# A trunk kernel on eight cores: one tile of latent and f columns per k with matmuls of 336 columns, and the broadcast of the bounds held until x has landed

## The chip, the cores and the metric

The kernel runs on the 8 cores of one Trainium2 chip. Each core is a program of its own engines: TensorE (PE, matrix products into PSUM), VectorE (DVE), ScalarE (ACT), GpSimd (POOL) and SyncE (SP, which issues most transfers). The cores don't talk to each other; core c works on one of two request groups and one chunk of 128 tokens of it. The metric is the device time of the slowest core in microseconds, lower is better.

## The reference

An encoder trunk of one layer for two groups of 512 tokens, in 32-bit floating point. What matters here:

```python
h = rmsnorm(x, norm_mix_pre)                  # x: 512 x 1024
z = h @ w_in                                  # splits into cq 256, ckv 128, kr 32, hq, hff, hfb, hi, hg 512 each
a = rmsnorm(mla(cq, ckv, kr, ...), att_out_norm)   # 8 heads, softmax over all 512 tokens
r = hgrn2(hq, hff, hfb, hi, hg, lb_fwd, lb_bwd, hg_out_norm)  # f = lb + (1 - lb) * sigmoid(hf), both directions
x = x + rmsnorm(concatenate([a, r]) @ w_o, norm_mix_post)
x = x + rmsnorm(square(relu(rmsnorm(x, norm_mlp_pre) @ w_up)) @ w_down, norm_mlp_post)
x = x + rmsnorm((p @ w_ple) * sigmoid(x @ w_ple_gate), norm_ple)
```

The bounds `lb` come from a softmax over a single layer, less its first entry.

## The kernel before

**Stages.** Every weight matrix is cut into tiles of 128 x 1024 numbers (512 KB) and streamed in order by SP into buffers `raw`. ScalarE copies each tile, rounded, into `high` (L592), VectorE makes `low` = raw - high (L845), and TensorE runs three matmuls per product: high x hh, low x hh, high x hl (L1126, L1128, L1130, "passes"). `hh` and `hl` are the high and low parts of the transposed x (`xt`), made per k (128 of the 1024 rows) by ScalarE (L614) and VectorE (L872). Four pairs of high and low are kept, so `high` of tile n waits until TensorE has used tile n - 4. `busy_work` matmuls (WARMING of them, L1292) fill TensorE before the first data are there.

**Stage one** computes the latent columns (160 for all four token chunks, 416 for chunk 0: `lat`, banks 0 to 3) and the f columns (512 for three chunks: `f`, banks 4 to 6). A lat tile holds two k side by side (2 x 416), an f tile too (2 x 512). Per k and pass that is one matmul of 416 columns, three of 160 and three of 512. The first lat tile and the first f tile are loaded, split and used in halves (`half`, L607 and L867), so that TensorE can start on k = 0 (L1138, `first_rows`). Then come g (chunk 0), h, q, hg and v.

**Around it.** `x_sq`: ScalarE squares xt, VectorE adds the squares up (L880); `x_sum`: eight small matmuls by a column of 1/1024 (L1300); `x_root`: VectorE adds EPS, GpSimd takes the root (L548), which gives `rstd_x`. `lat_read` and `sig` read the banks with it. `lat_root` (L505, L507) gives the latent rows' own norm, `lat_norm` applies it, and `lat_turn` transposes the result on TensorE (L1247). `bounds` makes the hgrn bounds: a 4 KB load (`lb_small`), exponential on ScalarE (L620), three steps on VectorE, then on GpSimd's queue a store to memory (L529) and the broadcast of 512 KB to all partitions (L531, tile `lb`). `spread` (L535 to L542) prepares the bounds on GpSimd, after `x_root` in its program. `p_turn` transposes the softmax's numerators `prob`; `value` are the v matmuls in pieces. The last stage is `gate`: its 1024 columns are read in three pieces (512, 256, 256).

**Order.** A list of steps, `schedule()` with the string MIDDLE, is written out by hand; each engine walks through it and runs its own share of each step, in order. Semaphores do the rest. SP's order of loads is that of TILES, with `xt` of k + 1 ahead of tile k + 1.

## Time and profile before

| | us |
|---|---|
| median of 3 runs (lowest, highest) | 272.17 (271.57, 273.63) |
| the profiled execution | 275.37 |
| its span, on the slowest core (core 4) | 273.5 |
| spans of the eight cores, 0 to 7 | 271.5, 270.0, 268.7, 271.0, 273.5, 268.2, 267.3, 268.4 |
| busy on core 4: PE, DVE, ACT, POOL | 258.6, 212.3, 187.3, 36.2 |

The profile is one execution; its span is what the rows count from, and 1.87 us lie around it. PEclk in the views is the TensorE clock that was granted, 1.00 for 2.4 GHz. Busy time of TensorE is modelled, so the starts of matmuls tell more than their durations.

### The profile page before, as it was taken

What the parts mean: (1) busy time and instruction counts of PE and PEld (TensorE: products, weight loads), DVE (VectorE), ACT (ScalarE), POOL (GpSimd) and SP (SyncE); (2) the same over time, 40 slices, a digit from 0 to 9 for tenths busy, and PEclk for the clock granted to TensorE, in tenths of its full rate; (3) what the DMA queues carried; (4) which work ended last, traced back from release to release, by engine and by line L of the source; (5) the groups of instructions that cost most, each with busy time, mean ns of one, the idle gap of its engine ahead of it and who ended that gap; (6) DMA issues with size and microseconds to landing.
All of it is one profiled execution on the core that took longest, in us unless ns stands there. A gap on an engine that the chain in (4) does not pass through costs nothing. (4 is left out here: it accounts for less than half of the span.)

```text
span 273.5 us, 3603 instructions; the slowest of 8 cores (267.3 to 273.5 us)
## 1 busy us (share of the span) xinstructions
PE 258.6 (95%) x1240; PEld 206.5 (75%) x1240; DVE 212.3 (78%) x271; ACT 187.3 (68%) x283; POOL 36.2 (13%) x47
## 2 busy tenths in 40 slices
PE   7889789999999999999999999999999999999990
PEld 6768688866577688889887768888888887888760
DVE  0665942789999956564799997989898989887963
ACT  2574924979489643452778898897889778774861
POOL 1100057201016000000030013030303000001002
PEclk9999959999999999999999999999999999999997
DMA  6999998598478306656259949999999999997002
GB/s 144 284 294 257 331 300 262 166 265 312 152 257 244 149 0 188 217 233 231 78 169 282 385 96 300 325 314 352 326 337 345 324 266 343 338 339 311 1 1 77
DMA packets 20050, 65.60 MB, mean 240 GB/s; under 512 B 2368, under 2 KB 3264, under 8 KB 20032
## 3 DMA queue, kind: packets, MB, share of 16 engines
q1 hardware_dynamic: 18272, 61.43, 68.9%
q10 hardware_dynamic: 1440, 3.28, 4.0%
q0 software_dynamic: 320, 0.66, 1.4%
q8 instruction: 10, 0.16, 0.3%
q14 instruction: 8, 0.07, 0.1%
HBM read 64.31 MB, written 0.53 MB: 237 GB/s over the span
## 5 line engine op out<-in xcount | busy, mean ns | idle before, releaser
L845 DVE TENSOR_TENSOR low<-raw,high 128x1024 fp32r<-128x1024 f32 (+2 forms) x110 | 132.1, 1229 | 23.8 <-ACT high L592 23.7
L592 ACT ACTIVATE high<-raw 128x1024 fp32r<-128x1024 f32 (+2 forms) x110 | 112.5, 1048 | 28.5 <-PE ps L1130 22.1
L1126 PE MATMUL ps<-high,hh 128*128 128x512 f32 (+2 forms) x116 | 49.4, 426 | 1.5 <-DVE low L845 1.5
L1128 PE MATMUL ps<-low,hh 128*128 128x512 f32 (+2 forms) x116 | 43.9, 379 | 0.0
L1130 PE MATMUL ps<-high,hl 128*128 128x512 f32 (+2 forms) x116 | 43.8, 378 | 0.0
L1126 PEld LDWEIGHTS ps<-high,hh 128*128 128x128 f32 x116 | 22.8, 196 | 8.1 <-DVE low L845 4.0
L1128 PEld LDWEIGHTS ps<-low,hh 128*128 128x128 f32 x116 | 22.8, 197 | 4.3 <-issue 1.4
L1130 PEld LDWEIGHTS ps<-high,hl 128*128 128x128 f32 x116 | 22.6, 195 | 4.1
L1130 PE MATMUL ps<-high,u_low 128*128 128x512 f32 x64 | 25.5, 398 | 0.0
L1126 PE MATMUL ps<-high,u_high 128*128 128x512 f32 x64 | 25.3, 396 | 0.0
L1128 PE MATMUL ps<-low,u_high 128*128 128x512 f32 x64 | 25.2, 394 | 0.0
L1126 PE MATMUL ps<-high,b_high 128*128 128x512 f32 x64 | 20.9, 407 | 0.5 <-DVE low L845 0.5
L1128 PE MATMUL ps<-low,b_high 128*128 128x512 f32 x64 | 20.2, 396 | 0.0
L1130 PE MATMUL ps<-high,b_low 128*128 128x512 f32 x64 | 20.1, 395 | 0.0
L1128 PEld LDWEIGHTS ps<-low,u_high 128*128 128x128 f32 x64 | 12.0, 188 | 3.0
L1130 PEld LDWEIGHTS ps<-high,b_low 128*128 128x128 f32 x64 | 12.0, 188 | 2.9
L1128 PEld LDWEIGHTS ps<-low,b_high 128*128 128x128 f32 x64 | 12.0, 188 | 2.9
L1130 PEld LDWEIGHTS ps<-high,u_low 128*128 128x128 f32 x64 | 12.0, 188 | 2.8
L1126 PEld LDWEIGHTS ps<-high,u_high 128*128 128x128 f32 x64 | 12.0, 188 | 2.8
L1126 PEld LDWEIGHTS ps<-high,b_high 128*128 128x128 f32 x64 | 11.3, 188 | 3.6 <-DVE low L845 1.3
L581 POOL TENSOR_TENSOR u_row<-rl 128x512 f32<-128x512 f32 x8 | 8.7, 1108 | 34.0 <-ACT rl L813 34.0
L688 ACT ACTIVATE prob<-ps,neg_max 128x512 f32<-128x512 f32 x8 | 5.5, 687 | 9.0 <-DVE neg_max L950 8.9
(218 smaller groups left out, 400.7 us busy)
## 6 DMA issues: line engine op xcount, KB each, us to landing
raw<-in_w_stream SPq DMA_DIRECT2D x105, 512.0 KB, 9.4
xt<-in_x_t SPq DMA_DIRECT2D x7, 256.0 KB, 11.3
gains<-in_gain_rows ACTq DMA_DIRECT2D x3, 512.0 KB, 5.9
raw<-in_w_stream SPq DMA_DIRECT2D x3, 416.0 KB, 12.3
w_q<-in_w_uq SPq DMA_DIRECT2D x1, 768.0 KB, 12.5
lb<-lb_kept POOLq DMA_DIRECT2D x1, 512.0 KB, 10.5
w_kv<-in_w_ukv SPq DMA_DIRECT2D x1, 512.0 KB, 13.7
k_t<-kr_t ACTq DMA_DIRECT2D x1, 512.0 KB, 8.8
```

Of the source, the lines that this page charges most:

```text
L581: pool.tensor_tensor(u_row[:, c % 2, :], rl[:, c % 2, :], rl[:, c % 2, :], ALU.mult).then_inc(u_made, 1)
L592: act.activation(high[n % PAIRS][:, cols], raw[slot][:, cols], ACT.Copy).then_inc(high_made, 1)
L688: act.activation(prob[:, h % 2, :], ps[:, h % 2, :], ACT.Exp, bias=small["neg_max"][:, h:h + 1], accum_out=small["p_sum"][:, h:h + 1]).the ...
L845: dve.tensor_tensor(low[n % PAIRS][:, cols], raw[raw_slot(n)[0]][:, cols], high[n % PAIRS][:, cols].bitcast(F32), ALU.subtract).then_inc(l ...
L1126: pe.matmul(out, act_high, w_high[:, cols], start=start, stop=False)
L1128: pe.matmul(out, act_high, w_low[:, cols], start=False, stop=False)
L1130: last = pe.matmul(out, act_low, w_high[:, cols], start=False, stop=stop)
```

## The change

It does five things.

- Stage one: the tiles lat and f give way to one tile `both` per k: 416 latent and 512 f columns, loaded by two transfers (lat, then f). Two of the four chunks (1 and 2) now take 160 latent columns and 176 f columns in one matmul of 336, into banks 1 and 2, and the other 336 f columns into banks 5 and 6. Per k and pass: one matmul of 416, one of 160, four of 336, one of 512. In k = 0, which comes in halves, two of 176 columns stand beside it.
- The start: x of k = 0 is split ahead of the first halves; `bounds` stands behind x of k = 1 and its `x_sq`, and its 4 KB load behind ScalarE's first table load; WARMING falls from 22 to 18. The first f half is loaded by SP and no longer by ScalarE's queue.
- The broadcast of the bounds waits until the last xt has landed (on GpSimd, ahead of the transfer).
- `x_sq` steps stand closer to their x, and `x_sum` between the two parts of k = 6 (before: behind six k).
- Behind it: `value.1.7` ahead of `p_turn.0`; the cq transposes into bank 3 for bank 2; `sig` of chunks 1 and 2 in two pieces each; the last 512 gate columns in matmuls of 256, so that piece 1 can be read before piece 2 is done; and GpSimd's sums of the last norm (`root_of_parts`) go to VectorE (`gate_sum`).

```diff
-WARMING = 22
+WARMING = 18
...
+COUNT["both"] = KD
+KINDS = ["both", "g", "h", "q", "hg", "v", "wo", "ple", "up", "down", "gate"]
+TILES = [(k, j) for k in KINDS for j in range(COUNT[k])]
 NT = len(TILES)
...
+OWN_LAT = LAT + Q_LORA
+BOTH = OWN_LAT + BANK
+SIDE = (LAT + BANK) // 2
+LAT_AT = (0, SIDE - LAT, SIDE - LAT, 0)
+SIG_DONE = {0: 1, 1: 3, 2: 5, 4: 6, 3: 7}
 RAW = 7
...
+    def both(*ks):
+
+        for k in ks:
+            s.extend([("use", k, (None, 0)), ("use", k, (None, 1))])
+
+    s += [("xs", 0), ("half", 0), ("half", 1), ("xs", 1), ("x_sq", 0), ("bounds",)]
     split(1)
     both(0)
     s.append(("xs", 2))
     split(2)
-    s.append(("xs", 3))
+    both(1)
+    s += [("xs", 3), ("x_sq", 1)]
     split(3)
-    both(1)
-    s += [("xs", 4), ("x_sq", 0)]
+    both(2)
+    s += [("xs", 4), ("x_sq", 2)]
     split(4)
-    s += [("xs", 5), ("x_sq", 1)]
+    both(3)
+    s += [("xs", 5), ("x_sq", 3), ("x_sq", 4)]
     split(5)
-    s += [("xs", 6), ("x_sq", 2)]
+    both(4)
+    s += [("xs", 6), ("x_sq", 5)]
     split(6)
-    s += [("xs", 7), ("x_sq", 3), ("x_sq", 4)]
+    both(5)
+    s += [("xs", 7), ("x_sq", 6)]
     split(7)
-    s += [("x_sq", 5), ("x_sq", 6), ("x_sq", 7)]
-    both(2)
-    s.append(("x_sum",))
+    s += [("x_sq", 7), ("use", 6, (None, 0)), ("x_sum",), ("use", 6, (None, 1))]
+    both(7)
     split(8)
     s.append(("x_root",))
     split(9)
-    s.append(("spread",))
-    s.append(("sig_table",))
-    both(3)
+    s += [("spread",), ("sig_table",)]
...
+                if kind == "both":
+                    done = half_loaded if n == 0 else (raw_loaded[slot], raw_loaded[slot])
+                    row, first = divmod(j, 2)
+                    lat = w_stream[STREAM_AT["lat"] + row, :, first * OWN_LAT:(first + 1) * OWN_LAT]
+                    f = w_stream[STREAM_AT["f"] + row, :, first * BANK:(first + 1) * BANK]
+                    sp.dma_start(raw[slot][:, BANK:BOTH], lat).then_inc(done[0], 16)
+                    sp.dma_start(raw[slot][:, 0:BANK], f).then_inc(done[1], 16)
...
                     pool.wait_ge(lb_stored, 16)
+                    pool.wait_ge(x_loaded[KD - 1], 16)
                     pool.dma_start(lb[:, 0:2, :], lb_kept.unsqueeze(0).to_broadcast([P, 2, BANK])).then_inc(lb_spread, 16)
...
-            act.dma_start(raw[1][:, 0:BANK], w_stream[STREAM_AT["f"], :, 0:BANK]).then_inc(half_loaded[1], 16)
-            act.dma_start(lb_small[:, :], hg_lb.rearrange("d (a b) -> (d a) b", b=64)).then_inc(lb_loaded, 16)
             act.wait_ge(filled, 3)
             act.activation(one_col[:, :], minus_half[:, 0:1], ACT.Exp)
+            act.dma_start(lb_small[:, :], hg_lb.rearrange("d (a b) -> (d a) b", b=64)).then_inc(lb_loaded, 16)
...
-                    act.wait_ge(used, END["lat"])
+                    act.wait_ge(lat_done, 1)
...
+                    if u in (1, 2):
+                        act.activation(decay[:, u, SIDE:BANK], ps[:, u, 0:SIDE - LAT], ACT.Sigmoid,
+                                       scale=rstd_x[:, t:t + 1]).then_inc(sig_made, 1)
+                        act.activation(decay[:, u, 0:SIDE], ps[:, DECAY_BANK[u], 0:SIDE], ACT.Sigmoid,
+                                       scale=rstd_x[:, t:t + 1]).then_inc(sig_made, 1)
...
+                elif kind == "gate_sum":
+                    i, = args
+                    total = small["ssq_n"][:, 4:5]
+                    dve.wait_ge(gate_squared, i + 1)
+                    if i > 1:
+                        dve.wait_ge(n_eps, 2)
+                    dve.tensor_scalar(total, total, small["ssq_n"][:, 4 + i:5 + i], EPS if i == 1 else 0.0, ALU.add,
+                                      ALU.add).then_inc(n_eps, 1)
...
+            def both_rows(k, part, wh, wl):
+
+                if k == 0 and part == 0:
+                    return first_rows(wh, wl)
+                if part == 0:
+                    pe.wait_ge(x_low_made, k + 1)
+                    groups = [(0, 0, BANK, OWN_LAT), (3, 3, BANK, LAT), (1, 1, SIDE, SIDE), (2, 2, SIDE, SIDE)]
+                else:
+                    groups = [(0, 4, 0, BANK), (1, 5, 0, SIDE), (2, 6, 0, SIDE)]
+                    if k == 0:
+                        groups += [(t, t, SIDE, SIDE - LAT) for t in (1, 2)]
+                for t, bank, first, n in groups:
+                    rows = slice(t * P, (t + 1) * P)
+                    last = passes([(ps[:, bank, 0:n], slice(first, first + n))], hh[:, k, rows], hl[:, k, rows], wh, wl,
+                                  k == 0 and first != SIDE, k == KD - 1)
+                if part == 0 and k == KD - 1:
+                    last.then_inc(lat_done, 1)
+                return last
+
...
+                    if c == 0:
+                        last = by_columns(ps[:, GATE_BANKS[0], :], a_high, a_low, pair, KD // 2, wh, wl)
+                    else:
+                        width = BANK // 2
+                        for q in range(2):
+                            for i in range(2):
+                                k = 2 * pair + i
+                                first = i * BANK + q * width
+                                last = passes([(ps[:, GATE_BANKS[1 + q], 0:width], slice(first, first + width))],
+                                              a_high[:, k, :], a_low[:, k, :], wh, wl, k == 0, k == KD - 1)
+                            if q == 0 and pair == KD // 2 - 1:
+                                last.then_inc(gate_quarter, 1)
```

The fences below show, at three places, how the order of instructions changes.

TensorE, stage one. Before, behind k = 0 (`high_49` and `high_50` are the first pairs of lat and f): k = 1 takes the second half of the same lat pair.

```order
L1126 MATMUL ps<-high_49,hh 128x416 [waits x_low_made,low_made]
L1128 MATMUL ps<-low_53,hh 128x416
L1130 MATMUL ps<-high_49,hl 128x416
L1126 MATMUL ps<-high_49,hh 128x160
L1128 MATMUL ps<-low_53,hh 128x160
L1130 MATMUL ps<-high_49,hl 128x160
```

And with the change, from the last matmuls of k = 0 to the start of k = 1:

```order
L1162 MATMUL ps<-high_49,hh 128x176
L1164 MATMUL ps<-low_53,hh 128x176
L1166 MATMUL ps<-high_49,hl 128x176
L1162 MATMUL ps<-high_50,hh 128x416 [waits x_low_made,low_made]
L1164 MATMUL ps<-low_54,hh 128x416
L1166 MATMUL ps<-high_50,hl 128x416
L1162 MATMUL ps<-high_50,hh 128x160
L1164 MATMUL ps<-low_54,hh 128x160
L1166 MATMUL ps<-high_50,hl 128x160
L1162 MATMUL ps<-high_50,hh 128x336
```

What moved: k = 1 now reads the second pair, `high_50`, where it read `high_49`, and 336 columns stand where 160 stood.

ScalarE, the start. Before (`raw_62` and `raw_63` are the first lat and f tiles):

```order
L607 ACTIVATE high_49<-raw_62 128x416 [waits half_loaded0,dma_columns]
L620 ACTIVATE lb_small<-lb_small 16x64 [waits lb_step]
L614 ACTIVATE hh<-xt,columns_sb 128x512 [waits x_loaded0]
L607 ACTIVATE high_50<-raw_63 128x512 [waits half_loaded1]
L592 ACTIVATE high_49<-raw_62 128x416 [waits raw_loaded0]
L614 ACTIVATE hh<-xt,columns_sb 128x512 [waits x_loaded1]
L592 ACTIVATE high_50<-raw_63 128x512 [waits raw_loaded1]
```

With the change (`raw_62` and `raw_63` are the tiles of k = 0 and k = 1):

```order
L633 ACTIVATE hh<-xt,columns_sb 128x512 [waits x_loaded0,dma_columns]
L626 ACTIVATE high_49<-raw_62 128x416 [waits half_loaded0]
L626 ACTIVATE high_49<-raw_62 128x512 [waits half_loaded1]
L633 ACTIVATE hh<-xt,columns_sb 128x512 [waits x_loaded1]
L636 ACTIVATE x_square<-xt 128x512
L639 ACTIVATE lb_small<-lb_small 16x64 [waits lb_step]
L612 ACTIVATE high_50<-raw_63 128x928 [waits raw_loaded1]
```

What moved: the exponential of the bounds (`lb_small`) went from ahead of the first hh to ahead of the tile of k = 1, which is one operation of 928 columns.

TensorE, at x_sum, with the change (before, L1300 stood behind the f matmuls of the sixth k and ahead of the lat matmuls of the seventh):

```order
L1162 MATMUL ps<-high_51,hh 128x336
L1164 MATMUL ps<-low_55,hh 128x336
L1166 MATMUL ps<-high_51,hl 128x336
L1359 MATMUL ps<-mean_col,x_square 128x1 [waits x_added]
L1359 MATMUL ps<-mean_col,x_square 128x1 x3
L1162 MATMUL ps<-high_51,hh 128x512 [waits low_made]
```

What moved: x_sum went half a k later, into the middle of the seventh k.

## Rows read from the trace of the kernel before

**Rows 1.** The spans of the cores, with the mean granted TensorE clock.

```profile
core 4: 273.5 us, clock 0.982
...
core 6: 267.3 us, clock 0.992
```

**Rows 2.** Timeline, where lat_turn starts, cores 4 and 6: start us, duration, what.

```profile
53.56 0.60 PE L1247 MATMUL ps<-columns_sb,ckv_n 128*128 128x128 f32 x4
...
47.54 0.60 PE L1247 MATMUL ps<-columns_sb,ckv_n 128*128 128x128 f32 x4
```

**Rows 3.** The same view at x_sum, cores 3, 4, 5: [idle before it].

```profile
34.09 1.05 PE L1300 MATMUL ps<-mean_col,x_square 128*128 128x1 f32 x8 [2.16 <-DVE x_square L880]
...
35.08 1.87 PE L1300 MATMUL ps<-mean_col,x_square 128*128 128x1 f32 x8 [2.51 <-DVE x_square L880]
...
33.00 1.05 PE L1300 MATMUL ps<-mean_col,x_square 128*128 128x1 f32 x8 [0.75 <-DVE x_square L880]
```

**Rows 4.** Stretches, cores 4, 4, 3, 5: busy; then PEclk, DMA share.

```profile
30.00:40.00 10.00, 7.49 (x34) 6.69 (x34) 7.15 (x10) 6.12 (x9) 2.75 (x2) 0.75 1.00 310
...
40.00:50.00 10.00, 10.00 (x46) 8.33 (x46) 3.30 (x6) 5.33 (x18) 6.01 (x7) 0.91 0.77 239
...
30.00:40.00 10.00, 7.84 (x37) 6.57 (x36) 6.24 (x8) 5.40 (x8) 4.56 (x4) 0.83 1.01 314
...
30.00:40.00 10.00, 9.25 (x55) 7.94 (x55) 5.17 (x7) 5.01 (x7) 5.65 (x4) 1.00 1.01 324
```

**Rows 5.** Timeline of core 6, TensorE in the last k of stage one.

```profile
36.84 0.35 PE L1126 MATMUL ps<-high,hh 128*128 128x416 f32 x1
...
37.49 0.27 PE L1128 MATMUL ps<-low,hh 128*128 128x160 f32 x1
...
37.60 0.27 PE L1130 MATMUL ps<-high,hl 128*128 128x160 f32 x1
...
38.66 0.39 PE L1128 MATMUL ps<-low,hh 128*128 128x512 f32 x1
...
40.53 0.40 PE L1126 MATMUL ps<-high,hh 128*128 128x512 f32 x1
```

**Rows 6.** Timeline of core 4, the start.

```profile
1.38 6.63 PE L1292 MATMUL ps<-busy_work 128*128 128x512 f32 x22 [1.38 <-POOL busy_work L523]
...
7.68 0.26 ACT L620 ACTIVATE lb_small<-lb_small 16x64 f32<-16x64 f32 x1 [1.52 <-DVE lb_small L858]
...
8.69 0.73 PE L1138 MATMUL ps<-high,hh 128*128 128x416 f32 x4 [0.69 <-ACT hh L614]
...
12.59 0.63 ACT L592 ACTIVATE high<-raw 128x512 fp32r<-128x512 f32 x1 [2.35 <-DMA raw<-in_w_stream]
```

**Rows 7.** Groups of core 4, 0 to 60 us: busy, mean ns | idle.

```profile
L592 ACT ACTIVATE high<-raw 128x1024 fp32r<-128x1024 f32 x12 | 12.6, 1058 | 11.3 <-PE ps L1130 8.5 <-DMA raw<-in_w_stream 2.8
...
L845 DVE TENSOR_TENSOR low<-raw,high 128x1024 fp32r<-128x1024 f32 x11 | 13.4, 1221 | 11.4 <-ACT high L592 11.4
```

**Rows 8.** Core 4: timeline of ScalarE; then GpSimd's DMA queue, 15.6 to 26.4 us.

```profile
26.54 0.73 ACT L614 ACTIVATE hh<-xt,columns_sb 128x512 fp32r<-128x512 f32 x1 [2.17 <-DMA xt<-in_x_t]
...
q0 software_dynamic: 144, 0.52, 26.9%
...
lb<-lb_kept POOLq DMA_DIRECT2D x1, 512.0 KB, 10.5
```

**Rows 9.** Timeline of core 4, GpSimd: x_root, and lat_root after spread.

```profile
37.23 1.96 POOL L548 TENSOR_TENSOR rstd_x<-ssq_x,minus_half 128x4 f32<-128x4 f32 x1 [20.97 <-DVE ssq_x L883]
...
49.83 0.25 POOL L505 TENSOR_SCALAR ssq_lat<-ssq_lat 128x5 f32<-128x5 f32 x1 [3.81 <-ACT front_junk L634]
```

**Rows 10.** Waits of TensorE, core 4, 60 to 110 us: total, times, longest.

```profile
PE ps L1247 <- ACT prob L688: 0.5, 1, 0.5
```

**Rows 11.** Timeline of core 4, the end.

```profile
266.14 0.66 ACT L829 ACTIVATE gate<-ps 128x256 f32<-128x256 f32 x2 [1.08 <-PE ps L1130]
...
268.32 0.29 POOL L517 TENSOR_SCALAR ssq_n<-ssq_n 128x1 f32<-128x1 f32 x1 [0.17 <-POOL ssq_n L517]
```

More of the change, by code:

```diff
@@ L173, in use @@
         s.append(("use", n, None))
-    def both(j):
-        for i in range(2):
-            s.extend([("use", 2 * j, (None, i)), ("use", 2 * j + 1, (None, i))])
-    s += [("half", 0), ("bounds",), ("xs", 0), ("half", 1)]
-    split(0)
-    s.append(("xs", 1))
+    def both(*ks):
+        for k in ks:
+            s.extend([("use", k, (None, 0)), ("use", k, (None, 1))])
+    s += [("xs", 0), ("half", 0), ("half", 1), ("xs", 1), ("x_sq", 0), ("bounds",)]
     split(1)
@@ L1170, in front @@
                     if k == 0 and kind == "q":
[L1171 removed]
+                        pe.wait_ge(cq_t_made, 2)
                     if k == 0 and kind == "h":
```

112 lines of the change are left out of this document (55 added, 57 removed).

## The prediction

> **What bounds the kernel now.** I read four views: the spans of the cores, the timeline of TensorE, its stretches with the granted clock, and the landings of the early transfers. The spans differ by 6.2 us, core 4 against core 6 [rows 1]. The timeline says where: lat_turn starts at 53.56 us on core 4 and at 47.54 us on core 6, and from there both need the same 219.9 and 219.8 us to their ends [rows 1, 2]. So whatever separates the cores lies before lat_turn; behind it TensorE is never long idle, and time saved ahead of it should pass to the end one for one.
>
> Before lat_turn, core 4 waits 2.51 us at x_sum for the sum of squares, core 3 2.16 us, core 5 0.75 us [rows 3]. The longer waits are paid twice. On core 4 the granted clock is 0.75 and 0.91 in the next two stretches of 10 us, on core 3 0.83 in one, on core 5 it stays 1.00 [rows 4]. That is 3.4 us of clock lost on core 4 (0.25 and 0.09 of 10 us) and 1.7 us on core 3. The x_sum rows show it too: eight small matmuls take 1.87 us on core 4, at the lower level of 1.2 GHz, against 1.05 us [rows 3].
>
> **Matmuls of 336 columns.** In the last k of stage one, a matmul of 160 columns starts 0.11 us after the one before (37.49 to 37.60), one of 512 takes 0.234 us (38.66 to 40.53 is eight of them), and a whole k takes 3.69 us [rows 5]. By columns, 160 would be worth 0.073 us, so each is 0.035 to 0.037 us dearer than its columns. The change keeps seven matmuls per pass and the same 2432 columns, but has one of 160 columns where there were three; 336 columns come to 0.153 us by the 512 row, above the 0.11 us floor. Two short ones less, in three passes: 0.21 us per k, so 3.48 us. The first k gets two more matmuls per pass (176 columns, at the floor) and gives 0.17 us back. Sum over eight k: 1.3 us less work. The two new shapes have no row; bounds are zero saved and 2.0 us saved (if 336 columns ran at 0.14 us).
>
> Here a rule speaks against the change. The Trainium skill (TensorE: Matmul & The Clock Gate, Back-to-back issue gap) gives a warm gap of N/2.4 + 2.5 ns, linear in columns, so equal columns and equal count would save nothing. The rows disagree: 0.11 us for 160 columns where it says 0.069. The same page's LDWEIGHTS section, P/1.2, or 107 ns for 128 columns, is what the 0.11 us resembles.
>
> **The start.** TensorE now fills until 8.01 us and starts the first real matmul at 8.69 us, released by hh [rows 6]. ScalarE reaches hh only after the exponential of the bounds at 7.68 us, for which it had idled 1.52 us [rows 6]. The change puts hh and the first halves ahead of it; the fill, shorter by four matmuls of 0.23 us, ends at 7.1 us and becomes the later of the two. The first k is 1.7 us of latent rows and 2.3 us of f, so it is done at about 11.2 to 11.6 us.
>
> Then comes a **new wait**, and I think it decides. Before, the second k could start on the second half of the latent tile, which lay there early. Now k = 1 needs a whole tile of 928 columns, latent and f together. It stands behind the same bytes (x0, x1, two latent pieces, two f pieces: 1440 KB) as the f half that ScalarE got at 12.59 us after 2.35 us of idling [rows 6]. ScalarE then needs 0.98 us and VectorE 1.13 us, from 1.058 and 1.221 us for 1024 columns [rows 7] less the missing 96, and 0.1 us for two hand-overs: k = 1 starts at 14.85 us. TensorE waits 3.3 to 3.6 us. Queued behind that wait are all its later matmuls; the exponential of the bounds, now ahead of this tile on ScalarE, waits for a 4 KB load issued some 2 us later than now; done at 7.94 us now [rows 6], it should be done by 11.5 us and hide behind the transfer.
>
> From there nothing should stop stage one. A k takes TensorE 3.48 us, while ScalarE and VectorE kept up with 3.69 us idling between tiles, and the transfers run ahead: seven k and x_sum (0.81) give 14.85 + 24.4 + 0.8 = 40.0 us for the end of stage one, at full clock. A wait of 3.3 us is longer than both that lowered the clock [rows 3, 4], so 1.7 us of clock, as on core 3, or 3.4, as on core 4, goes with it. I take 1.7: six cores had a wait of 1.4 to 2.5 us in the front, four of them lost 1.7 us (core 3 is their row) and two 3.4 (core 4 is theirs); both ends stay in the range. Stage one ends at 41.7 us, and with the 7.0 us of g and h matmuls ahead of lat_turn (40.53 to 47.54 on core 6 [rows 2, 5]) lat_turn starts at 48.7 us, 4.9 us earlier than now on core 4. The other cores start k = 1 earlier, so 41.7 us is also the maximum. A core like core 6 gains little or nothing: it has no long wait to lose.
>
> **The broadcast of the bounds.** On core 4 ScalarE idled 2.17 us for x6, until 26.54 us; the broadcast, 0.52 MB, had 26.9% of the sixteen DMA engines over 10.8 us, or 2.9 us of all of them, just then [rows 8]. Held until x has landed, it lets x7 land about 2.9 us earlier. With x_sum now near 35 us, x7 and its squares are done long before, so the 2.51 us wait goes; what is late next is the k = 1 tile above. The cost: GpSimd is held at the broadcast, and behind it stand x_root, spread and lat_root. It lands 10.5 us after its issue now [rows 8], so for an issue at 24 to 25 us at about 35 us, while spread can start at about 39 us: hidden, by some 4 us. But x_sum now stands 5.9 us ahead of the end of stage one, where it stood 8.3 us ahead; GpSimd's chain of 8.8 us from x_root to the end of spread (37.23 us to 49.83 less 3.81 us of idling [rows 9]) then ends about 4 us after stage one, and lat_root, which now starts 3.3 us after it (49.83 less 46.56, which is lat_turn less 7.0), is late by 0.7 us, or 1.4 us where lat_done releases lat_read sooner. Its slack to lat_turn should about absorb that. I put 0.3 us on the path (bounds 0 and 1.0).
>
> **The small edits.** value.1.7 is moved ahead of p_turn.0: 0.7 us of matmuls cover the 0.5 us wait for prob [rows 10], so 0.5 us less (bounds 0 and 0.5). ScalarE's two more sigmoid pieces cost it about 0.35 us each, where it waits for TensorE anyway: nothing. At the end, the sigmoid of piece 1 starts before the last 0.7 us of matmuls, so 0.33 of the 0.66 us pair leaves the path; one of GpSimd's two sums moves ahead and the other goes to VectorE, 0.29 us and its 0.17 us idling replaced by about 0.1 [rows 11]: 0.8 us less with the square that now starts earlier. The 48 matmuls of 256 columns cost 0.117 us each against 0.234, or 0.1 us more in all (bounds 0 and 0.4).
>
> **The sum,** against the profiled execution (275.37 us, of which 273.5 are the span and 1.87 lie around it): 48.7 + 219.9 - 0.5 - 0.8 + 0.1 + 0.3 = 267.7 us of span, 269.6 us. That execution lies 3.2 us over the median of the runs shown, 272.17, since core 4's waits were long in it. In the median run the slowest lat_turn was near 50.4 us (272.17 - 1.87 - 219.9). The new wait is there in every run, so I give 269.6 us for the median too: 1% under it.
>
> **Rivals.**
> First, the clock stays down longer after the new wait, 3.4 us as on core 4 [rows 4]: 271.3 us. For it speaks that the new wait would be the longest of all; against, that core 3 lost half of that at 2.16 us.
> Second, the tile of k = 1 is early enough, so that the wait is under about 1 us, as the 0.75 us of core 5 that left the clock alone [rows 3, 4]. Without clock loss 267.9 us, with the tile 1 us earlier 266.9 us. For it: half the queue's early work, a f half on ScalarE's queue, is gone. Against: the bytes ahead are the same.
> Third, slower: the held broadcast comes late. It decides once it lands after 39 us; from there every us moves spread, lat_root and lat_turn by one, and 2 us of waiting there adds 1.7 us of clock. Landing at 42 us gives 269.6 + 3.0 + 1.7 = 274.3 us, and with the first rival 276.0 us. For it: 10.5 us of landing is already long, and w_q, w_kv and g's tiles are in the queue. Against: 14 us lie between issue and need.
> Fourth, the change doesn't free x_sum: the sum is still late, because x comes late for another reason than the broadcast. Then 2.5 + 3.4 us stay, 275 us. Against it: x_sum is asked for only near 35 us.
> Fifth, a short matmul costs here no more than its columns, because another wait fills its place, and the shapes save nothing: 1.3 us are missing, 270.9 us. The 0.11 us [rows 5] speak against it. It is what the linear gap of the Trainium skill's page (TensorE: Matmul & The Clock Gate, Back-to-back issue gap) would make of this change.
>
> **Chances and range.** Forecast 0.50, longer clock loss 0.21, early tile 0.18, late broadcast 0.04, x_sum still late 0.03, no gain from the shapes 0.04. Eight in ten: from the early tile with some of its 266.9 left out, 267.4 us, to the longer clock loss with 1 us of late lat_root, 272.2 us. A difference of 1% (2.7 us) is about what a measurement of this kernel can tell from none. Under 269.45 us lie the early tile and somewhat under half of the forecast: 0.40. Over 274.9 us: 0.04. Within 1%: 0.56.
>
> **What would show it.** Right: no idle at x_sum; an idle of 2 to 3.5 us of TensorE before the first 416-column matmul of k = 1, put down to VectorE's low; a granted clock under 1 in 10 to 20 us; lat_turn at 47 to 50 us on all cores and within 3 us of each other; 336-column matmuls 0.15 us apart; the broadcast landing before 39 us. Wrong: the tile of k = 1 landing at 10 us, or a wait at lat_turn. All of it fails if the 219.9 us behind lat_turn are not constant once the front is shorter.

## The result, and the profile after

The change made the kernel slower: 288.67 us median (287.71 to 291.17, five runs) against 272.17 us (271.57 to 273.67) in the same comparison, a ratio of 1.0589 [1.0539, 1.0639]. The prediction was 269.6 us with a range of 267.4 to 272.2 us, and 0.04 for slower.

The profiled execution took 287.71 us. Spans of the cores, with the mean granted TensorE clock; they answer to [rows 1], where it was 0.98 and 0.99:

```profile
core 0: 285.5 us, clock 0.885
core 1: 285.6 us, clock 0.890
...
core 3: 282.5 us, clock 0.891
core 4: 284.3 us, clock 0.887
...
die 0 (median of its cores): 284.9 us, clock 0.890
die 1 (median of its cores): 284.3 us, clock 0.887
```

All eight cores lost a tenth of their clock. The page of the profile says where; in this line the span is cut into 40 slices, a digit for each. The kernel before has 9 in every slice from the seventh to the last but one.

```profile
PEclk9999999988888888888888888888888999999998
```

Stretches of core 4: busy and instructions of PE, PEld, DVE, ACT, POOL, then PEclk, DMA share, GB/s.

```profile
56.00:58.00 2.00, 2.00 (x7) 1.19 (x6) 1.97 (x6) 2.00 (x4) 0.00 (x0) 0.87 1.06 307
58.00:60.00 2.00, 2.00 (x7) 1.28 (x6) 2.00 (x4) 2.00 (x4) 0.00 (x0) 0.81 1.00 335
...
60.00:200.00 140.00, 139.46 (x633) 114.59 (x633) 105.63 (x141) 87.63 (x140) 17.45 (x20) 0.81 0.69 209
...
216.00:218.00 2.00, 2.00 (x10) 1.65 (x9) 0.66 (x1) 2.00 (x4) 1.38 (x2) 0.88 1.01 322
218.00:220.00 2.00, 2.00 (x10) 1.58 (x9) 1.90 (x2) 1.97 (x3) 0.66 (x1) 1.00 0.97 299
```

The clock falls between 56 and 59 us, depending on the core, and comes back between 217 and 219 us, on all cores of both dies; each core is without it for about 160 us. 0.81 is neither of the two levels of [rows 4] (1.2 and 2.4 GHz): it is steady, and TensorE is busy all the while. What it costs stands in the starts of the 512-column matmuls (pairs of them, core 4, before and then after):

```profile
180.13 0.62 PE L1130 MATMUL ps<-high,b_low 128*128 128x512 f32 x2
180.60 0.63 PE L1126 MATMUL ps<-high,b_high 128*128 128x512 f32 x2
```

```profile
180.45 0.69 PE L1164 MATMUL ps<-low,b_high 128*128 128x512 f32 x2
180.98 0.69 PE L1166 MATMUL ps<-high,b_low 128*128 128x512 f32 x2
```

0.265 us for one, where it was 0.235: 13% more. Over the 160 us that is 18 us, and 18 us is what core 4 lost behind lat_turn (284.3 less 46.76 is 237.5 us, against 219.9). The Trainium skill (TensorE: Matmul & The Clock Gate, Seeing it yourself) names such a state, a peak-current limiter that takes a whole die to 13/16 of the clock once three cores of it run dense matmuls. The 0.81 agrees. The rest does not: eight cores ran dense matmuls in the kernel before too, at 1.00, and most falls here took only two or six cores.

A run counts as **fallen** here when it took 284 us or more (none lies between 277.9 and 284.0 us), which is when the mean granted clock of two or more of its cores lies under 0.95; all five runs of the changed kernel fell, three on all eight cores and two on six.

The front itself got shorter, as meant. The timeline of core 4 at lat_turn (start, duration, [idle before]); it answers to [rows 2], 53.56 us:

```profile
44.67 0.39 PE L1166 MATMUL ps<-high,hl 128*128 128x512 f32 x1
46.76 0.63 PE L1306 MATMUL ps<-columns_sb,ckv_n 128*128 128x128 f32 x4 [1.70 <-DVE ckv_n L929]
```

lat_turn starts at 45.4 to 47.9 us on the eight cores, and there is no wait at x_sum any more [rows 3]. But TensorE now waits at lat_turn, 0.7 us on core 3 and 1.7 to 1.8 us on the other seven. The reason is on GpSimd (core 0), whose chain from x_root to lat_root has no idle time left in it but 0.43 us for the broadcast; it answers to [rows 9], where 3.81 us were idle ahead of lat_root:

```profile
35.07 1.05 POOL L553 TENSOR_SCALAR lb_rest<-lb 128x1024 f32<-128x1024 f32 x1 [0.43 <-DMA lb<-lb_kept]
36.11 2.53 POOL L554 TENSOR_SCALAR lb<-lb,columns_sb 128x512 f32<-128x512 f32 x1
...
43.09 0.66 POOL L560 DMA_DIRECT2D tri<-in_masks  x1
43.82 0.25 POOL L522 TENSOR_SCALAR ssq_lat<-ssq_lat 128x5 f32<-128x5 f32 x1
44.16 1.21 POOL L524 TENSOR_TENSOR rstd_lat<-ssq_lat,minus_half 128x5 f32<-128x5 f32 x1
```

### The profile page after: what moved, and what is told of

Its sections match the earlier page's. It is cut to its first block, busy times and chain, and to the rows that moved or that the text cites. A ratio compares the mean times of both kernels' runs of the same rounds, so it can differ in the third digit from the quotient of the medians.

```text
span 285.6 us, 3663 instructions; the slowest of 8 cores (282.5 to 285.6 us)
## 1 busy us (share of the span) xinstructions
PE 273.0 (96%) x1266; PEld 225.2 (79%) x1266; DVE 214.8 (75%) x272; ACT 189.5 (66%) x284; POOL 37.1 (13%) x45
## 4 chain that ended last, share of the span: by engine, by line
PE 73%; issue 9%; POOL 5%; SPq 4%; DMA 4%; DVE 2%; ACT 0%; DVEq 0%; POOLq 0%
PE ps L1162 18%; PE ps L1166 17%; PE ps L1164 17%; PE ps L1306 4%; DMA xt<-in_x_t 4%; PE ps L1408 3%; PE ps L1418 3%; PE ps L1452 3%; SPq L491 2%; PE ps L1394 1%; PE ps L1392 1%; SPq L490 1%; SPq L499 1%; DVE low L873 1%; PE ps L1434 1%
## 5 line engine op out<-in xcount | busy, mean ns | idle before, releaser
L873 DVE TENSOR_TENSOR low<-raw,high 128x1024 fp32r<-128x1024 f32 (+1 forms) x109 | 132.9, 1243 | 19.5 <-ACT high L612 18.6
L612 ACT ACTIVATE high<-raw 128x1024 fp32r<-128x1024 f32 (+1 forms) x109 | 113.4, 1055 | 26.1 <-PE ps L1166 20.6
L1162 PE MATMUL ps<-high,hh 128*128 128x512 f32 (+4 forms) x118 | 51.1, 433 | 2.0 <-DVE low L873 1.9
L1164 PE MATMUL ps<-low,hh 128*128 128x512 f32 (+4 forms) x118 | 44.7, 379 | 0.0
L1166 PE MATMUL ps<-high,hl 128*128 128x512 f32 (+4 forms) x118 | 44.6, 378 | 0.0
L1162 PE MATMUL ps<-high,b_high 128*128 128x512 f32 x64 | 23.1, 446 | 0.5 <-DVE b_low L1113 0.4
L1166 PE MATMUL ps<-high,b_low 128*128 128x512 f32 x64 | 22.3, 433 | 0.0
L1164 PE MATMUL ps<-low,b_high 128*128 128x512 f32 x64 | 22.3, 433 | 0.0
L1164 PEld LDWEIGHTS ps<-low,b_high 128*128 128x128 f32 x64 | 14.0, 219 | 2.8
L978 DVE TENSOR_REDUCE neg_max<-ps 128x1 f32<-128x512 f32 x8 | 5.5, 688 | 13.1 <-PE ps L1408 13.1
```

Of the source, the lines that this page charges most:

```text
L612: act.activation(high[n % PAIRS][:, cols], raw[slot][:, cols], ACT.Copy).then_inc(high_made, 1)
L873: dve.tensor_tensor(low[n % PAIRS][:, cols], raw[raw_slot(n)[0]][:, cols], high[n % PAIRS][:, cols].bitcast(F32), ALU.subtract).then_inc(l ...
L978: dve.tensor_reduce(small["neg_max"][:, h:h + 1], ps[:, h % 2, :], AX.X, ALU.max, negate=True).then_inc(max_made, 1)
L1162: pe.matmul(out, act_high, w_high[:, cols], start=start, stop=False)
L1164: pe.matmul(out, act_high, w_low[:, cols], start=False, stop=False)
L1166: last = pe.matmul(out, act_low, w_high[:, cols], start=False, stop=stop)
```

## The experiments

The ratios of this table compare the runs that kept the full clock, and the falls are counted beside them. The kernel before ran beside every variant on the same chip: e1 to e4 on one chip, c1 to c4 on a second, d1 to d4 on a third, f1 to f4 on a fourth, g1 and g2 on a fifth.

| kernel | TensorE waits at lat_turn, us | fallen, of runs | full-clock ratio to before |
|---|---|---|---|
| before (all comparisons) | none | 3 of 114 | 1 |
| after (first comparison, c1) | 0.7 to 1.8, 0.7 to 3.4 | 5 of 5, 8 of 13 | 0.996 [0.992, 1.000] |
| e4_no_hold | 0.4 to 1.7 | 3 of 5 | 0.988 [0.979, 0.996] |
| c3_split336 | 1.7 | 2 of 6 | 1.010 [1.004, 1.017] |
| c2_zero_hl | 0.7 to 3.1 | 2 of 12 | 0.998 [0.995, 1.001] |
| d4_zero_lows | 0.7 to 3.1 | 4 of 12 | 0.999 [0.995, 1.002] |
| d2_before_wait | 0.7 to 1.4 | 5 of 14 | 1.005 [1.002, 1.008] |
| d3_wait_back | 1.3 to 1.5 | 6 of 13 | 0.992 [0.989, 0.995] |
| g1_aligned_wait | 1.3 | 8 of 8 | none at full clock |
| e1_before_hold | none | 0 of 4 | 0.988 [0.982, 0.995] |
| e2_pause | none to 0.4 | 0 of 10 | 0.998 [0.995, 1.001] |
| e3_shapes | 0.4 | 1 of 10 | 0.993 [0.990, 0.997] |
| c4_lat_root_first | none | 1 of 6 | 0.988 [0.983, 0.993] |
| d1_copy_first | none | 2 of 9 | 0.993 [0.990, 0.996] |
| f1_aligned | none | 0 of 6 | 0.992 [0.989, 0.995] |
| f2_aligned_pause | none | 2 of 12 | 1.004 [1.001, 1.007] |
| f3_hold_tail | none | 0 of 6 | 0.990 [0.987, 0.993] |
| f4_before_aligned | none | 1 of 12 | 0.997 [0.995, 1.000] |
| g2_wait_at_g | none | 1 of 7 | 1.008 [1.004, 1.012] |

The waits are those of the profiled run. With a wait of 0.7 us or more on some core, 43 of 88 runs fell; with none or 0.4 us, 8 of 82 of the variants and 3 of 114 of the kernel before.

Two things in the clocks of the fallen runs sharpen this. First, cores fall in **pairs**: 0 and 1, 2 and 3, 4 and 5, 6 and 7 have either both a mean clock under 0.95 or both over it, in every run here; in 38 of the 51 fallen runs of the changed kernel and the variants, one pair of a die fell and the other didn't. Second, there are **two kinds** of falls. In the mild one (284.1 to 291.6 us) the fallen cores have a mean clock of 0.88 to 0.89. In the deep one (295.0 to 305.6 us) all four cores of one die fall, and the lowest has 0.81 to 0.83. All three falls of the kernel before were deep, and so were 5 of 170 runs of the others, at about the same rate. The mild falls make the difference: 40 of 88 runs with the wait, 6 of 82 without, none of 114 of the kernel before. Every profiled fall is a mild one; what the deep one looks like inside, no trace shows.

**Which part.** Four kernels, planned before it was seen that the fall is a matter of odds.

```diff
                     pool.wait_ge(lb_stored, 16)
+                    pool.wait_ge(x_loaded[KD - 1], 16)
```

> The kernel before with one line of the change: GpSimd holds the broadcast of the bounds until the last xt has landed. It takes the wait at x_sum away and nothing else. Theory A (the granted clock falls to 0.81 because TensorE has worked through the front without a pause of 2 us at 30 to 40 us, on all cores): the pause goes here too, so the clock falls to 0.81 near 56 us and the time is 284 to 292 us. Theory B (it is the new tiling or another edit, not the missing pause): clock 1.00 behind the front and 268 to 271 us. Theory C (it is the hold itself, by what it does to the transfers): 284 to 292 us as with A; the run without the hold tells A from C.

270.78 us (269.37 to 271.66), ratio 0.988. The clock stayed up in all four runs although no core had a pause at x_sum. That speaks against theory A and the hold (C), as far as four runs can; f3 below, with the same hold and no pause either, adds six more without a fall. By itself the hold gives 1.2%.

```diff
                     last.then_inc(x_summed, 1)
+                    pe.wait_ge(x_rstd, 1)
```

> The changed kernel, and TensorE waits behind x_sum until the root of x is there: a pause of 2 to 5 us near 32 us, which before lay there by itself. It costs the pause and 1.7 to 3.4 us of clock. Theory A: no 0.81 behind it, 270 to 275 us. Theories B and C: 0.81 stays from 56 us on, and the pause comes on top: 290 to 296 us.

273.25 us (271.39 to 274.76), none fallen. By itself this spoke for theory A. But the pause also moves TensorE behind GpSimd's chain, and the wait at lat_turn is gone on seven cores (0.4 us on the eighth): two things changed at once.

```diff
-                    groups = [(0, 0, BANK, OWN_LAT), (3, 3, BANK, LAT), (1, 1, SIDE, SIDE), (2, 2, SIDE, SIDE)]
+                    groups = [(0, 0, BANK, OWN_LAT), (1, 1, BANK, LAT), (2, 2, BANK, LAT), (3, 3, BANK, LAT)]
...
-                    groups = [(0, 4, 0, BANK), (1, 5, 0, SIDE), (2, 6, 0, SIDE)]
+                    groups = [(0, 4, 0, BANK), (1, 5, 0, BANK), (2, 6, 0, BANK)]
```

> The changed kernel with the column shapes of before (160 and 512, no 336), one tile per k still. Theory B (tiling): the clock stays at 1.00 behind the front and the time is 268 to 272 us. Theories A and C: 0.81 stays, and 1.3 us of lost saving on top: 288 to 292 us.

271.77 us, one run of ten at 300.95. (With the shapes went their banks and the sigmoid in two pieces.) It looked like theory B; but stage one is longer here, and the wait at lat_turn shrinks from 1.7 to 0.4 us as well. The one fall is of the deep kind.

```diff
-                    pool.wait_ge(x_loaded[KD - 1], 16)
```

> The changed kernel without the hold of the broadcast. Theory C (the hold): clock 1.00, 268 to 272 us. Theory A: x comes late again only if the broadcast's bytes delay it by more than the 5.9 us that x_sum now stands ahead of the end of stage one allow; x_sum waits under 1 us, the clock falls to 0.81 all the same, 286 to 291 us. Theory B: as A.

Three runs at 287 to 288 us and two at 270.3 and 270.6: the first sight of both kinds of run in one kernel.

**Odds, data, density.** The changed kernel again:

> The changed kernel, unaltered, once more beside the others. The first four experiments showed that the fall of the granted clock to 0.81 comes in some runs of a kernel and not in others (twice in 48 runs of three variants and the kernel before; three times in five without the hold). Theory D (the fall is a matter of odds, which the denser stage one raises): most runs at 286 to 291 us, but perhaps some at 268 to 271 us. If it was a matter of the one chip or hour, all runs come to 268 to 271 us.

Eight of 13 fell (284.4 to 295.0 us), five came to 271.5 to 273.3 us. So at the full clock the change is worth 0.4%, with an interval that reaches none (0.992 to 1.000), and what made it slower is how often the clock falls.

```diff
-                    dve.scalar_tensor_tensor(hl[:, k, :], xt[:, k, :], col(C_MIX + k), hh[:, k, :].bitcast(F32),
+                    dve.scalar_tensor_tensor(hl[:, k, :], hh[:, k, :].bitcast(F32), 1.0, hh[:, k, :].bitcast(F32),
```

> The changed kernel with hl made as hh less hh, so that it is all zeros: the correction by the low part of x is left out of the result. Every instruction, its shape and its time stay; a third of the matmuls of stage one and of g, h, q, hg and v now multiply zeros. Theory E (the fall answers to what the matmuls draw, so to the data too): all runs at 268 to 271 us. If it answers to the instruction stream alone (how densely matmuls stand): most runs at 286 to 291 us as the control.

Two of 12 fell. Fewer than the control, but not none; d4 below doubles the dose.

```diff
-                    groups = [(0, 0, BANK, OWN_LAT), (3, 3, BANK, LAT), (1, 1, SIDE, SIDE), (2, 2, SIDE, SIDE)]
+                    groups = [(0, 0, BANK, OWN_LAT), (3, 3, BANK, LAT)]
+                    for t in (1, 2):
+                        groups += [(t, t, SIDE, SIDE - LAT), (t, t, BANK, LAT)]
...
+                    at = SIDE - LAT if first == BANK and t in (1, 2) else 0
```

> The changed kernel with the 336-column matmuls on the latent side of k = 1 to 7 cut in two, 176 and 160 columns: same banks, same reads by ScalarE, same columns, but two short matmuls where one stood, each 0.11 us where 0.153 us did for both: 0.067 us more, twelve... six times in each pass-set of k, so 0.4 us per k and 2.8 us in all. Theory F (how densely columns follow each other in stage one decides): no fall to 0.81, or rarely, and 271 to 273 us. Rival (the banks, the two-piece sigmoid or another edit decides, not the density): falls as often as the control, 289 to 293 us.

276.8 us median and two of six fallen, the full-clock ones 4.7 us over those of c1 by their medians: a thinner stage one didn't prevent the fall. The wait at lat_turn is still there (1.7 us).

```diff
                 elif kind == "lat_root":
                     root(rstd_lat[:, :], small["ssq_lat"][:, :], lat_squared, CHUNKS + 1, lat_eps, lat_rstd)
+                    pool.tensor_scalar(lb[:, 2, :], lb[:, 0, :], col(C_SEL), None, ALU.mult).then_inc(lb_step, 1)
...
+                    pool.dma_start(tri[:, 0:M_SELECTED, :], masks[:, 3 * LEVEL_JOBS:, :]).then_inc(tri_loaded, 16)
```

(The lines moved are the last four operations of spread and the tri load; they stood ahead of x_root's branch in the program text and ran behind x_root.)

> The changed kernel with four of the five operations of spread and the tri load moved behind lat_root on GpSimd. It should take the new wait of 1.7 us at lat_turn away (rstd_lat comes some 4 us earlier). In runs at full clock that is worth 1.0 to 1.7 us: 267 to 269.5 us. Theory F: a front without that wait is denser still, so the clock falls at least as often as in the control. Rival (the wait at lat_turn is what brings the fall, by what follows it on all cores at once): no fall, 267 to 270 us in nearly all runs.

269.71 us median, ratio 0.988, one of six fallen. lat_turn starts at 44.5 to 47.4 us without a wait. The densest front so far fell least: theory F was in doubt, as far as six runs can tell.

**The wait at lat_turn.**

Against c4:

```diff
-    ... sig.1 high.h2 lat_turn kr_copy lat_copy low.h2 ...
+    ... sig.1 lat_turn kr_copy lat_copy high.h2 low.h2 ...
```

> The variant with lat_root ahead of spread, and lat_turn with ScalarE's two copies of it moved ahead of high.h2, for whose tile ScalarE waited 2.4 to 3.4 us while TensorE waited up to 2.8 us for the copies. So far the clock fell to 0.81 in 18 of 29 runs of variants in which TensorE waits 0.7 to 1.7 us for ckv_n at lat_turn (full data), and in 4 of 77 runs of those in which it waits 0 to 0.4 us there. Theory G (that wait, at the same place on all cores within 2 us, is what brings the fall): this one has none, so at most 1 run in 6 falls, and the others come to 268 to 269.5 us. Theory F (a denser front, whatever waits it has): this is the densest of all, so more than half of the runs fall, to 283 to 288 us.

Two of nine, against "at most one in six": near G, far from F. At full clock 270.5 to 272.8 us, no better than c4: TensorE, ahead of everybody now, waits for k_t (0.6 us on core 0) and for a tile (2.8 us) instead.

```diff
                 elif kind == "lat_root":
+                    pool.wait_ge(lat_squared, CHUNKS + 1)
+                    for i in (3, 4):
+                        pool.tensor_scalar(x_square[:, i, :], lb[:, 1, :], -1.0, 1.0, ALU.mult, ALU.add).then_inc(waste, 1)
```

> The kernel before, with two more operations of GpSimd (1.5 us each) ahead of lat_root, into a buffer that nobody reads: TensorE should wait 1.5 to 2 us for ckv_n at lat_turn, as in the changed kernel; the tiling, the pauses ahead of x_sum and all else stay. Theory G: the clock falls in more than a third of the runs, to 288 to 302 us; the others come to 273.5 to 276 us. Theory F: no more falls than the kernel before (2 of 47).

Five of 14 fell, 289.3 to 301.2 us, and none of the 32 runs of the kernel before beside them. Two GpSimd operations whose output nobody reads do to the kernel before what the whole change did, if less often; four of the five falls are mild, the kind that the kernel before didn't show in 114 runs. The profiled run shows a die that fell beside one that didn't:

```profile
core 4: 286.6 us, clock 0.888
...
die 0 (median of its cores): 269.7 us, clock 0.991
die 1 (median of its cores): 286.6 us, clock 0.888
```

and the fall on core 4, some 6 us behind the restart:

```profile
48.78 0.63 PE L1251 MATMUL ps<-columns_sb,ckv_n 128*128 128x128 f32 x4 [0.74 <-DVE ckv_n L905]
```

```profile
54.00:56.00 2.00, 2.00 (x9) 1.46 (x8) 1.60 (x3) 1.45 (x3) 0.00 (x0) 0.91 0.98 196
56.00:58.00 2.00, 2.00 (x5) 0.89 (x4) 1.10 (x2) 0.64 (x2) 0.00 (x0) 0.81 1.04 280
```

The cores of the fallen die started lat_turn at 48.3 to 49.9 us, those of the other at 48.4 to 51.4 us, two of them having waited 2 us at x_sum.

The same two operations in c4 (the wait is put down to cq there, which is made right behind ckv_n):

> The variant with lat_root ahead of spread, and the same two added operations of GpSimd ahead of lat_root: the wait of about 1.7 us at lat_turn comes back, by another way than in the changed kernel. Theory G: the clock falls in more than half of the runs again (13 of 18 in the changed kernel), to 284 to 290 us. Rival (what GpSimd does beside TensorE at 40 to 50 us, or chance, made the variant fall in only 1 run of 6): 1 in 6 again, the rest at 270 to 272 us.

Six of 13, against one of six (c4) and two of nine (d1) without: it points the same way, but counts as small as these don't prove it by themselves.

```diff
-                dve.tensor_tensor(low[n % PAIRS][:, cols], raw[raw_slot(n)[0]][:, cols],
+                dve.tensor_tensor(low[n % PAIRS][:, cols], high[n % PAIRS][:, cols].bitcast(F32),
...
-                    dve.tensor_tensor(low[0][:, cols], raw[0][:, cols], high[0][:, cols].bitcast(F32),
+                    dve.tensor_tensor(low[0][:, cols], high[0][:, cols].bitcast(F32), high[0][:, cols].bitcast(F32),
...
-                    dve.scalar_tensor_tensor(hl[:, k, :], xt[:, k, :], col(C_MIX + k), hh[:, k, :].bitcast(F32),
+                    dve.scalar_tensor_tensor(hl[:, k, :], hh[:, k, :].bitcast(F32), 1.0, hh[:, k, :].bitcast(F32),
```

> The changed kernel with hl and every low of a weight made as zeros (high less high): the corrections by low parts are left out of the result; instructions, shapes and times stay, and in stage one two matmuls of three multiply zeros. With hl alone zero the clock fell in 2 of 12 runs, against 8 of 13 of the control beside it. Theory E (the fall answers to what the matmuls draw): no run falls, all at 270.5 to 273 us, though the wait of 1.7 us at lat_turn is there. If the data don't matter: more than half of the runs at 284 to 290 us.

Four of 12: theory E fell as it was put. With c2, 6 of 24 against 13 of 18 with full data: the data may change the odds, but zeros in two of three matmuls of stage one don't prevent the fall. (The Trainium skill, TensorE: Matmul & The Clock Gate, Seeing it yourself, says that zeroed inputs run unthrottled; inputs zero throughout weren't tried here.)

**In step or not.** The profiled dies that fell had all their cores at lat_turn within 1.6 us, but for one within 2.5 us. That is not enough for a fall: in the profiled run of c3, which kept its clock, the cores of die 0 came within 1.6 us as well, each behind a wait of 1.7 us. So the cores were brought closer by a longer fill. The first kernel is d1 with it.

```diff
-WARMING = 18
+WARMING = 34
```

> The variant without a wait at lat_turn (lat_root ahead of spread, the copies ahead of high.h2), with 34 fill matmuls for 18: stage one starts 3.7 us later, when the tile of k = 1 has landed on nearly every core, so that the wait for it, 0.2 to 2.8 us and different on each core, goes and the cores of a die reach lat_turn within about 1 us. Cost 1 to 3 us on the slowest core: 271 to 274 us at full clock. Theory H (a die falls when its four cores run in step): more than half of the runs fall, to 284 to 290 us, without any wait at lat_turn. Theory G (the wait at lat_turn alone): as the variant itself, 2 of 9 or fewer.

None of six fell, 270.6 to 271.2 us. All eight cores start lat_turn within 0.9 us. Theory H, put as "in step is enough", is wrong.

e2_pause with the longer fill:

```diff
-WARMING = 18
+WARMING = 34
```

> The changed kernel with the pause of 2.3 us behind x_sum, and 34 fill matmuls for 18, so that the pauses of all cores lie within about 1 us. Without the longer fill it fell in none of 10 runs; its cores were up to 4 us apart. Theory H (in step): it falls now, in more than a third of the runs. Theory A (a pause in the middle of the front keeps the clock up): none or one, at 274 to 278 us.

Two of 12, at 291.6 and 305.6 us. That is under the third of theory H and over theory A's none or one, and isn't a test of step: in the profiled run the pause cost the cores different amounts of clock and they came to lat_turn 3.6 us apart.

The kernel before with it:

```diff
-WARMING = 22
+WARMING = 38
```

> The kernel before with 38 fill matmuls for 22, and nothing else: 3.7 us later start, and the early waits for hh gone; the waits at x_sum shrink as the transfers gain 3.7 us on TensorE. At full clock 272 to 275 us. Theory H: its cores are in step now, so the clock falls in a quarter of the runs or more (2 of 79 before), though nothing waits at lat_turn and no matmul has 336 columns. Theories G and B (wait, tiling): no more than before.

One of 12. In step within 1.2 us, it falls rarely too. At full clock 272.0 to 272.6 us, steadier than the kernel before beside it (271.0 to 274.3 us).

f1_aligned with the two operations of GpSimd that d2 added:

```diff
                 elif kind == "lat_root":
+                    pool.wait_ge(lat_squared, CHUNKS + 1)
+                    for i in (3, 4):
+                        pool.tensor_scalar(x_square[:, i, :], lb[:, 1, :], -1.0, 1.0, ALU.mult, ALU.add).then_inc(waste, 1)
```

> The aligned variant (34 fill matmuls, no wait at lat_turn, none of 6 runs fell) with two more operations of GpSimd, 1.5 us each, ahead of lat_root, so that TensorE waits 1 to 2 us at lat_turn on every core. Theory G (that wait is what lets the clock fall): more than a third of the runs fall, to 285 to 291 us, the rest at 272 to 273 us. If the wait has nothing to do with it: none or one, as the aligned variant.

**Eight of eight**, 288.2 to 289.2 us, all of the mild kind: one run on all eight cores, the others on two, four or six. f1 and g1 differ only in those two operations, and in the chip; on g1's chip none of 12 runs of the kernel before and one of seven of g2 fell. TensorE of core 0 at lat_turn, f1_aligned, and the stretches behind:

```profile
47.03 0.39 PE L1166 MATMUL ps<-high,hl 128*128 128x512 f32 x1
47.26 0.60 PE L1306 MATMUL ps<-columns_sb,ckv_n 128*128 128x128 f32 x4
```

```profile
54.00:56.00 2.00, 2.00 (x7) 1.00 (x6) 1.97 (x3) 1.49 (x2) 0.00 (x0) 1.00 1.04 193
...
70.00:200.00 130.00, 128.44 (x663) 103.36 (x662) 108.21 (x143) 93.49 (x147) 18.46 (x21) 1.00 0.77 239
```

The same of g1_aligned_wait:

```profile
46.72 0.39 PE L1170 MATMUL ps<-high,hl 128*128 128x512 f32 x1
48.42 0.63 PE L1310 MATMUL ps<-columns_sb,ckv_n 128*128 128x128 f32 x4 [1.31 <-DVE cq L935]
```

```profile
54.00:56.00 2.00, 2.00 (x8) 1.33 (x7) 1.97 (x3) 2.00 (x4) 0.47 (x1) 0.88 1.06 200
...
70.00:200.00 130.00, 129.46 (x596) 107.43 (x595) 96.29 (x131) 80.52 (x132) 16.13 (x19) 0.81 0.65 207
```

1.3 us of idle time, on all cores at once (lat_turn at 48.4 to 49.2 us), then a restart at the full clock, and 6 us later 0.81. With the wait alone, the cores of the profiled run 3 to 6 us apart (c1, d2, d3), 19 of 40 runs fell; in step alone (f1, f4), one of 18; with both, all eight. By pairs of cores it is 24 of 160, one of 72 and 18 of 32.

```diff
                     if k == 0 and kind == "g":
                         pe.wait_ge(x_eps, 1)
+                        pe.wait_ge(lat_squared, 1)
```

> The kernel before, where TensorE waits ahead of the first g matmul until the first square of the latent rows is made: a wait of 1.5 to 2.5 us between stage one and g, some 6 us ahead of lat_turn, where nothing waits. Theory G, read strictly (the wait has to stand at lat_turn): no more falls than the kernel before (3 of 102), 274 to 277 us. Rival (any wait of 1 to 2 us behind stage one does it): a third of the runs fall, as with the wait at lat_turn (5 of 14), to 289 to 301 us.

One of seven, which is fewer than d2's five of 14, but too few runs to tell the two rates apart. The wait was 2.0 us on every core, and the cores of die 0 came nearly in step to lat_turn (51.2 to 51.7 us). This is what happened to the clock of core 1, whose wait ended at 43.00 us:

```profile
40.00:44.00 4.00, 2.01 (x9) 1.33 (x8) 3.90 (x6) 4.00 (x17) 2.63 (x3) 1.00 1.00 293
44.00:46.00 2.00, 2.00 (x7) 1.63 (x6) 0.16 (x1) 1.27 (x3) 1.46 (x2) 0.62 0.99 315
46.00:48.00 2.00, 2.00 (x6) 1.54 (x6) 2.00 (x6) 1.07 (x2) 0.00 (x0) 0.53 0.83 269
```

It restarted at 1.00 and was at the lower level some 2 us later, for about 3 us; cores 3, 5 and 6 lost as much, the other four nothing. In e2, behind a pause of 2.3 us, six of eight did (0.70 to 0.87 from 30 to 40 us). So the pauses that brought few falls also cost clock at once on many cores. Whether that spares a core is not shown, and one core speaks against it: core 0 of the changed kernel restarted at 46.42 us, had 0.50 from 48 to 51 us, and fell to 0.81 at 58 us with the others. Why a wait at g or at x_sum does less than one at lat_turn stays open.

**A version that beats both.**

```diff
 e1_before_hold, with the change's MIDDLE string, GATE_BANKS, gate_quarter and gate_sum
```

> The kernel before with the hold of the broadcast and those parts of the change that lie behind lat_turn: value.1.7 ahead of p_turn.0, the last 512 gate columns in matmuls of 256, GpSimd's sums moved to VectorE. The hold alone gave 0.988 of the kernel before; the others were put at 0.5, 0.8 and minus 0.1 us in the prediction: 269.0 to 271.0 us, ratio 0.983 to 0.987. No theory has a wait at lat_turn or 336 columns here; by theory H it falls more often than the kernel before, since the x_sum waits that set its cores apart are gone: one run in ten to one in four. By theory G no more than the kernel before.

270.45 us (269.10 to 270.82), ratio 0.990 [0.987, 0.993], none of six fallen: 1.0% faster than before, short of the 0.983 to 0.987 expected, and no faster than e1's 0.988 with the hold alone. Behind lat_turn its cores need 218.8 to 219.7 us, six of them 219.1 or less, where [rows 1, 2] have 219.9.

## Why the prediction was wrong

The step that failed is the one that carried the sum: "from there both need the same 219.9 and 219.8 us to their ends", with time saved ahead of lat_turn passing to the end one for one. Core 4 needed 237.5 us (284.3 less 46.76). The constant was read from cores that all ran at 1.00 behind the front, and no rival had the clock of that stretch in it; each clock loss it knew was one of the front, of 1.7 or 3.4 us. The 0.04 that it gave to anything slower than 274.9 us stood on a late broadcast and a late x_sum, and neither came. It did end with the sentence that all fails if the 219.9 us are not constant, but gave it no price.

What turned it over is a term that was named and mis-sized: lat_root late, "0.3 us on the path (bounds 0 and 1.0)". It was 1.7 to 1.8 us on seven of eight cores. From x_root to the end of the tri load behind spread GpSimd took 11.1 us on core 0 (32.69 to 43.75) where [rows 9] gave 8.8: one operation cost 2.53 us instead of 1.57, another 1.48 instead of 0.62, and 0.43 us went for the broadcast. The broadcast landed as forecast, but x_sum came at 31.5 to 33.1 us and not near 35, so that on two cores GpSimd waited 0.4 and 1.1 us for it, where the prediction had 4 us to spare. No slack absorbed any of this. At full clock c4 puts a price on the wait: ratio 0.988 for 0.996. As a trigger of the fall it costs 16 us. "A wait at lat_turn" did stand among the signs of being wrong, but without a price.

Point by point, at full clock:

- **Shapes.** Right in stage one: 336 columns came 0.15 to 0.16 us apart, 176 and 160 at 0.11. Split again (c3), 2.8 us were expected back and the full-clock runs were 4.7 us longer. But the 1.3 us saved didn't reach the end: with the old shapes (e3) the wait at lat_turn was 0.4 us instead of 1.7, and the ratio 0.993 instead of 0.996. TensorE came 1.3 us earlier to a result that wasn't there. The prediction also let the linear gap of the Trainium skill (TensorE: Matmul & The Clock Gate, Back-to-back issue gap) speak against the change; the section gives it for an isolated matmul and says that it under-counts small ones that each load weights, with which the 0.11 us agree.
- **The tile of k = 1.** Oversized for the first profile: the wait was nothing to 2.1 us, no core lost clock by it, and lat_turn came at 47.9 us at the latest, where 48.7 was forecast. In c1 it was nothing to 4.2 us; core 4 met the 3.3 to 3.6 us forecast (3.5) and core 1 passed them, and three cores lost clock. It is the largest thing that sets the cores apart there. c1, core 1, and the clock it cost:

```profile
15.11 0.72 PE L1162 MATMUL ps<-high,hh 128*128 128x416 f32 x1 [4.17 <-DVE low L873]
```

```profile
10.00:20.00 10.00, 5.83 (x24) 5.35 (x24) 6.98 (x11) 5.78 (x9) 0.76 (x1) 0.72 0.97 326
20.00:30.00 10.00, 10.00 (x60) 9.70 (x59) 8.49 (x12) 8.11 (x12) 0.57 (x1) 0.93 1.02 335
```

- **x_sum.** Right: no wait. By e1 the hold alone does it, and is worth 1.2% with the old shapes.
- **The broadcast.** It landed at 34 to 35 us, as forecast, 10 us behind its issue.
- **p_turn.** Half wrong. The wait for prob went, but 0.8 us for p_tr (L1418) took its place in c1 and in f3.
- **The end.** f3 against [rows 1, 2] gives 0.8 to 1.1 us less behind lat_turn on six cores for this and p_turn together; 1.2 were forecast (0.5, 0.8 and minus 0.1). c1 shows 219.2 to 219.8 us on six cores: with the new front 0.1 to 0.7 us of it are left.
- **The sum.** Full-clock runs of the changed kernel took 271.5 to 273.3 us, 2 to 4 us over the 269.6, near "longer clock loss" (271.3), but by another way: 1.7 us of wait at lat_turn for 0.3. That is 0.4% faster than before, not 1%.

What is shown: the fall of the clock is the loss; a kernel with a short wait of TensorE at lat_turn falls far more often, with the old tiling (d2 against none of 32 beside it) and the new (g1 against f1); without that wait, or with 0.4 us of it, the changed kernel's variants fell in 4 of 31 runs (c4, d1, e3, f1), with it in 13 of 18. What stays open: whether the two operations that d2, d3 and g1 add on GpSimd act by the wait alone, as no run has the wait at lat_turn made by TensorE itself (the changed kernel has the wait without added operations); why the place matters; why the changed kernel fell in 13 of 18 runs and d2 in 5 of 14 (denser front, or cores closer together); why the first comparison had no full-clock run, with 18 of 20 pairs fallen where c1 had 10 of 52; why its fall came 10 to 13 us behind the restart, and in d2 and g1 5 to 7; and what ends it.

## What to carry to other kernels

When a kernel runs on all cores, read the granted clock by stretches before any other difference: a steady level that is neither of the usual two explained more here than every wait on the page of the profile. A wait of 1 to 2 us that all cores meet at the same place cost ten times its length here; take it away (here by one order on GpSimd) before making the work ahead of it denser, and count fallen runs beside the median. A remainder that is constant over cores is constant only for the clock at which it was read.

## What was unexpected of the hardware

- Falling needs little: 1.3 us of idle time lie between none of six runs (f1) and eight of eight (g1).
- The pair of cores falls, not the die: in 38 of 51 fallen runs one pair of a die had a mean clock of 0.88 to 0.89 and the other 0.97 to 1.00. In one run of the changed kernel cores 6 and 7 kept 0.991 and 0.995 and spans of 269.0 and 265.3 us, and the other six had 0.88 to 0.89 and 283.4 to 286.4 us.
- The fall lasts the same wherever it starts: about 160 us on every core of the three profiles that have it, from some 55 to 215 us in d2 and g1, and in the changed kernel from 56 to 58 until 217 to 219 us.
- The granted clock reads 0.81, but 512-column matmuls took 0.265 us for 0.235, or 0.88 of the speed.
- A wait of 1.3 us at lat_turn was followed by no lower level within the next 5 us on any of the 14 cores that had it in d3 and g1. One of 1.7 us was followed by some 3 us at 0.50 on three of 30 cores, one of 2.0 us at g on four of eight, of the same execution.
